# Summing the squares of five norms on GpSimd ahead of TensorE's ones-matmuls

### What does this kernel compute?

```python
def rmsnorm(x, g):
    y = x * lax.rsqrt(jnp.mean(x * x, axis=-1, keepdims=True) + EPS)
    return y * g

h = rmsnorm(r, g_mix)                       # "mix"
proj = h @ w_in                             # pooling input u, and B | C | h of the short convolution
r = r + concat(pool_mix(u), bg * conv3(cg * hv)) @ w_out
h2 = rmsnorm(r, g_ffn)                      # "ffn"
a, v = split(causal_dwconv(h2 @ w_up))      # width 3
r = r + (silu(a) * v) @ w_down
gate = sigmoid(rmsnorm(r, g_ple) @ w_ple_gate)   # "ple"
r = r + gate * (p @ w_ple_proj)
y = rmsnorm(r, g_final)                     # "fin"
```

### Which lines change?

Five norms of tile A's time are "folded": Pool adds their squared pieces in a tree, and PE multiplies what is left by the ones: one term for block 3's `mix` norm (8 terms before), two for block 4's (8 before), one each for the final norms of blocks 0, 1 and 2 (5 before, three of them sums that DVE still makes). The pieces lie in six places (`PLACE`): pieces 6 and 7 take the places that the first adds have emptied, so ACT waits there for an add and no longer for a matmul. Pool's adds stand between its other work: those of block 3 ahead of the weight loads of the second down stage, those of block 4 in the last down stage, those of the final norms between the residual adds of the gate stage, with the last three of block 2 behind the stage. PE's ones-matmuls of the folded norms come in one place each, for blocks 0 and 1 after step 4 of the next block's gate stage (after step 2 before); ACT's squares of block 4 come some steps earlier, and the PSUM banks of the sums are taken later.

```diff
--- before.py
+++ after.py
@@ -119,6 +119,20 @@
 PROJ_ORDER = (0, 1, 2, 4, 5, 6, 3, 7)
 X4S = (4, 5, 6, 7)
 GSQ = (0, 1, 2, 3, 6, 7, 0, 1)
+
+FOLDED = (("mix", 3), ("mix", 4), ("fin", 0), ("fin", 1), ("fin", 2))
+PLACE = (0, 1, 2, 3, 4, 5, 1, 3)
+GPLACE = (0, 1, 2, 3, 6, 7)
+
+ADD_SQ = {(0, 1): 1, (2, 3): 3, (4, 5): 5, (1, 3): 7}
+ADD_AFTER = {(0, 2): ((0, 1), (2, 3)), (4, 1): ((4, 5), (1, 3)), (0, 4): ((0, 2), (4, 1))}
+DVE_ADDS = ((0, 1), (2, 3), (4, 5))
+
+
+def last_adds(kind, b):
+
+    return ((0, 2), (4, 1)) if (kind, b) == ("mix", 4) else ((0, 4),)
+
 
 X_PIECE = {0: (0, 0, 1, 1, 2, 2, 3, 3), 1: (4, 4, 4, 4, 5, 5, 8, 8), 2: (6,) * 4 + (7,) * 4, 3: (11,) * 8, 4: (10,) * 8}
 
@@ -276,6 +290,8 @@
                     self.take_scr("row", S, g, keep=True)
             if t == 0 and b < 2:
                 self.hold_stat("mix", b + 1)
+            if b == 3:
+                self.hold_stat("fin", 2)
             for g in range(4):
                 self.take_banks(1, "u", b, g)
             if t == 0 and b < 2:
@@ -354,8 +370,11 @@
                         self.take_banks(len(S), "pm", S, g)
 
     def walk_gate(self, t, bi, b):
-        self.hold_stat("fin", b)
+        if b > 2:
+            self.hold_stat("fin", b)
         for oc in range(8):
+            if bi and oc == 3 and t == 0:
+                self.hold_stat("fin", TILES[t][bi - 1])
             self.take_banks(1, "gt", b, oc)
             if bi == 0 and oc == 0 and t == 0:
                 self.take_root("mix", 4)
@@ -366,7 +385,7 @@
                 self.rest_stat("ple", TILES[t][-1])
             if t == 0 and bi == 1 and oc == 7:
                 self.give_root("mix", 3)
-            if bi and oc == 2 and t == 0:
+            if bi and oc == 4 and t == 0:
                 self.take_root("fin", TILES[t][bi - 1])
                 self.rest_stat("fin", TILES[t][bi - 1])
             if bi and oc == 5 and t == 1:
@@ -497,14 +516,20 @@
 
         def sq_at(kind, b, k):
 
-            n = BN[b]
+            if (kind, b) in FOLDED:
+                return place_at(kind, b, PLACE[k])
+            if kind == "fin":
+                o = GSLOT[b] * BW
+                return GB[:, GSQ[k], o:o + BN[b]]
+            return h_at(b, k)
+
+        def place_at(kind, b, p):
+
             if (kind, b) == ("mix", 3):
-                o = k // 2 % 3 * BW
-                return GB[:, 6 + k % 2, o:o + n]
-            if kind == "fin" or (kind, b) == ("mix", 4):
-                o = (0 if kind == "mix" else GSLOT[b]) * BW
-                return GB[:, GSQ[k], o:o + n]
-            return h_at(b, k)
+                o = p // 2 * BW
+                return GB[:, 6 + p % 2, o:o + BN[b]]
+            o = (0 if kind == "mix" else GSLOT[b]) * BW
+            return GB[:, GPLACE[p], o:o + BN[b]]
 
         def norm_in(kind, b, k):
             if (kind, b) == ("mix", 4):
@@ -521,6 +546,8 @@
 
         def terms(kind, b):
 
+            if (kind, b) in FOLDED:
+                return [("sum", add) for add in last_adds(kind, b)]
             pairs = NORMS[kind, b][0]
             out = [("pair", m) for m in range(pairs)] + [("sq", k) for k in range(2 * pairs, 8)]
             if kind == "fin" and pairs:
@@ -594,7 +621,9 @@
                     if i == 0:
                         bank_free(("st", kind, b))
                         w.wait_ge(dve_done, DVE("ones"))
-                    if what == "pair" and kind == "fin":
+                    if what == "sum":
+                        w.wait_ge(pool_done, POOL("add", kind, b, *m))
+                    elif what == "pair" and kind == "fin":
                         w.wait_ge(dve_done, DVE("pair", kind, b, m))
                     elif what == "pair":
                         w.wait_ge(pool_done, POOL("pair", kind, b, m))
@@ -602,8 +631,9 @@
                         w.wait_ge(dve_done, DVE("sq", kind, b, m))
                     else:
                         w.wait_ge(act_done, ACT("sq", kind, b, m))
-                    e.matmul(stat_at(kind, b), ONES[:, :], sq_at(kind, b, 2 * m if what == "pair" else m),
-                             start=i == 0, stop=i == len(todo) - 1).then_inc(pe_done, PE.tick("one", kind, b, i))
+                    rhs = place_at(kind, b, m[0]) if what == "sum" else sq_at(kind, b, 2 * m if what == "pair" else m)
+                    e.matmul(stat_at(kind, b), ONES[:, :], rhs, start=i == 0,
+                             stop=i == len(todo) - 1).then_inc(pe_done, PE.tick("one", kind, b, i))
                     i += 1
                     if i == len(todo):
                         PE.also("stat", kind, b)
@@ -697,8 +727,8 @@
                         else:
                             for oc in ocs:
                                 group(("dn", pi, oc, S), S, unit(t, DN0[pi] + oc), nk, g_at, ready)
-                    if t == 0 and pi == 1 and gi in (1, 2):
-                        ones("mix", 3, 4)
+                    if t == 0 and pi == 1 and gi == 2:
+                        ones("mix", 3)
 
             def last_down_stage(t):
                 ready = g_ready(t, 2)
@@ -711,8 +741,6 @@
                             group(("pd", b, oc), (b,), unit(t, DN0[2] + oc), 8, g_at, ready)
                         if oc > 5:
                             ones("ple", b, 1)
-                        if t == 0 and bi == 2 and oc == 1:
-                            ones("mix", 4, 4)
 
             def gate_stage(t):
                 ready = h_ready("ple")
@@ -735,11 +763,11 @@
                                            g_at(b, 4 + k), start=k == 0, stop=k == 1)
                         ins.then_inc(pe_done, PE.tick("gp", b, oc))
                         PE.also("unit", i)
-                        if b != LASTB and oc in (5, 7):
+                        if b == 3 and oc in (5, 7):
                             ones("fin", b, 1)
                         elif b == LASTB and oc >= 3:
                             ones("fin", b, 2 if oc == 7 else 1)
-                        if bi and oc == (2, 0)[t]:
+                        if bi and oc == (4, 0)[t]:
                             ones("fin", blks[bi - 1])
 
             ones("mix", 0)
@@ -793,8 +821,13 @@
                     w.wait_ge(dve_done, DVE("r", b, k))
                 else:
                     w.wait_ge(pool_done, POOL("r", b, k))
-                if k >= 6 and (kind == "fin" or (kind == "mix" and b > 2)):
-                    if kind == "fin" and b != LASTB and k == 7:
+                if k >= 6 and (kind, b) in FOLDED:
+                    if kind == "fin":
+                        w.wait_ge(dve_done, DVE("pair", kind, b, k - 6))
+                    else:
+                        w.wait_ge(pool_done, POOL("add", kind, b, *DVE_ADDS[k - 6]))
+                elif k >= 6 and kind == "fin":
+                    if b != LASTB and k == 7:
                         w.wait_ge(dve_done, DVE("pair", kind, b, 0))
                     else:
                         w.wait_ge(pe_done, PE("one", kind, b, k - 6))
@@ -919,8 +952,10 @@
                         close("ple", blks[bi - 1])
                     for oc in range(8):
                         square("ple", b, oc)
-                        if t == 0 and bi and oc >= 4:
-                            square("mix", 4, 4 * bi + oc - 8)
+                        if t == 0 and bi == 1 and oc >= 4:
+                            square("mix", 4, oc - 4)
+                        if t == 0 and bi == 2 and oc < 4:
+                            square("mix", 4, oc + 4)
                         if bi == len(blks) - 1 and oc == 4:
                             half(blks[0])
 
@@ -944,7 +979,7 @@
                             half(blks[bi + 1])
                         if bi and oc == 0:
                             square("fin", blks[bi - 1], 7)
-                        if bi and t == 0 and oc == 2:
+                        if bi and t == 0 and oc == 4:
                             close("fin", blks[bi - 1], AF.Identity)
                         if bi and t == 1 and oc == 0:
                             close("fin", blks[bi - 1])
@@ -1298,6 +1333,19 @@
                     e.dma_start(out=WS[:, slot, 0:cols], in_=wst_d[u, :, 0:cols]).then_inc(w_landed[slot], 16)
                     sent[0] += 1
 
+            def fold(kind, b, *adds):
+
+                for p, q in adds:
+                    if (p, q) in ADD_SQ:
+                        w.wait_ge(act_done, ACT("sq", kind, b, ADD_SQ[p, q]))
+                    for before in ADD_AFTER.get((p, q), ()):
+                        if kind == "fin" and before in DVE_ADDS:
+                            w.wait_ge(dve_done, DVE("pair", kind, b, DVE_ADDS.index(before)))
+                        else:
+                            w.wait_ge(pool_done, POOL("add", kind, b, *before))
+                    e.tensor_tensor(out=place_at(kind, b, p), in0=place_at(kind, b, p), in1=place_at(kind, b, q),
+                                    op=ALU.add).then_inc(pool_done, POOL.tick("add", kind, b, p, q))
+
```

(13 more changed lines are left out.)

### What did one profiled run look like?

The page is one execution under the profiler, slowest core; times in us unless marked ns, Lnnn a source line. Parts: engine busy times, 40 slices in busy tenths (PEclk is TensorE's granted clock), DMA queues, the critical chain, the costliest instruction groups (busy, mean ns, idle before and its releaser), DMA issues.

```text
span 823.2 us, 12670 instructions; the slowest of 8 cores (822.6 to 823.2 us)
## 1 busy us (share of the span) xinstructions
PE 793.7 (96%) x4140; PEld 774.0 (94%) x4140; DVE 556.9 (68%) x821; ACT 353.0 (43%) x580; POOL 306.1 (37%) x397
## 2 busy tenths in 40 slices
PE   4899999999999999999999999999999999999994
PEld 3699999999999999999999999999999999999984
DVE  3477746877655774577755768786887876677455
ACT  2523334555203552455536564315552142355464
POOL 2110115254412442244434574224355154245442
PEclk9999999999999999999999999999999999999997
DMA  8853352354372435334355318694477967656524
GB/s 254 250 166 110 105 139 90 115 156 138 117 235 56 126 77 165 92 118 139 103 156 149 98 53 250 210 259 129 139 226 211 308 169 178 206 156 219 166 85 166
DMA packets 36062, 129.28 MB, mean 157 GB/s; under 512 B 4224, under 2 KB 6912, under 8 KB 35232
## 3 DMA queue, kind: packets, MB, share of 16 engines
q0 software_dynamic: 30928, 107.38, 44.6%
q1 hardware_dynamic: 5072, 21.10, 8.4%
HBM read 119.44 MB, written 9.88 MB: 157 GB/s over the span
## 4 chain that ended last, share of the span: by engine, by line
PE 91%; DVE 4%; ACT 1%; issue 1%; DMA 1%; POOL 0%; SPq 0%; DVEq 0%; ACTq 0%; POOLq 0%
PE PS L581 73%; PE PS L567 14%; PE PS L605 3%; DVE H L1010 2%; PE PS L734 1%; DMA R<-xT 1%; DVE R L1010 0%; PE PS L643 0%; DVE SCR L1034 0%; DVE SCR L1247 0%; ACT PS L806 0%; POOL R L1371 0%; DVE SCR L1025 0%; ACT H L801 0%; ACT PS L820 0%
## 5 line engine op out<-in xcount | busy, mean ns | idle before, releaser
L581 PE MATMUL PS<-H,WS 128*128 128x418 f32 (+3 forms) x2560 | 494.4, 351 | 2.0 <-DVE H L1010 1.3
L581 PEld LDWEIGHTS PS<-H,WS 128*128 128x128 f32 x2560 | 477.9, 188 | 9.1 <-issue 3.4
L1164 DVE SCALAR_TENSOR_TENSOR SCR<-PS,VEC,SCR 128x832 f32<-128x832 f32 (+3 forms) x288 | 247.1, 872 | 74.0 <-ACT SCR L902 57.6
L1356 POOL TENSOR_TENSOR GB<-SCR 128x832 fp32r<-128x832 f32 (+3 forms) x72 | 112.4, 1560 | 201.1 <-DVE SCR L1164 126.4
L1298 POOL DMA_DIRECT2D WS<-wst x204 | 112.0, 552 | 187.7 <-PE PS L581 109.7
L902 ACT ACTIVATE SCR<-PS,VEC 128x832 f32<-128x832 f32 (+3 forms) x144 | 125.3, 875 | 115.6 <-PE PS L581 115.4
L581 PE MATMUL PS<-GB,WS 128*128 128x416 f32 (+1 forms) x712 | 138.3, 350 | 0.0
L581 PEld LDWEIGHTS PS<-GB,WS 128*128 128x128 f32 x712 | 132.9, 188 | 0.8
L567 PE MATMUL PS<-GB,WS 128*128 128x416 f32 (+1 forms) x488 | 95.0, 350 | 0.0
L567 PEld LDWEIGHTS PS<-GB,WS 128*128 128x128 f32 x488 | 90.8, 188 | 1.0 <-issue 0.4
L1010 DVE SCALAR_TENSOR_TENSOR H<-R,VEC,PS 128x416 fp32r<-128x416 f32 (+1 forms) x104 | 61.4, 637 | 44.1 <-ACT PS L820 44.1
(11 more groups left out here) (75 smaller groups left out, 382.4 us busy)
## 6 DMA issues: line engine op xcount, KB each, us to landing
WS<-wst POOLq DMA_DIRECT2D x188, 512.0 KB, 6.0
yT<-R SPq DMA_DIRECT2D x4, 1664.0 KB, 9.7
WS<-wst POOLq DMA_DIRECT2D x16, 384.0 KB, 4.5
R<-xT SPq DMA_DIRECT2D x2, 1664.0 KB, 11.1
R<-xT SPq DMA_DIRECT2D x6, 416.0 KB, 7.9
R<-xT SPq DMA_DIRECT2D x3, 832.0 KB, 10.9
GB<-pT POOLq DMA_DIRECT2D x5, 416.0 KB, 5.2
SCR<-xT SPq DMA_DIRECT2D x1, 1664.0 KB, 14.6
```

The source lines that it names most:

```text
L581: ins = e.matmul(PS[:, homes.bank[name] + bi, 0:BN[c] + halo], lhs[:, k, :], rhs(c, k), start=k == 0, stop=k == nk - 1)
L1164: e.scalar_tensor_tensor(out=scr(A, S), in0=psv(bk, S, 2 - d, n + 2 - d), scalar=vcol(FW + 44 * (2 - d) + c), in1=scr(A, S), op0=ALU.mult, ...
L1356: e.tensor_tensor(out=g_wide(S, j - PARTS[pi][0]), in0=scr(A, S), in1=scr(V, S), op=ALU.mult).then_inc(pool_done, POOL.tick("g", j, S))
```

### How long did it take before?

| | before |
|---|---|
| median of 3 runs | 825.0 us (824.54 to 826.01) |
| the profiled execution | 825.03 us; span 823.2 us on its slowest core |
| span of the cores | 822.6 to 823.2 us |
| PE busy | 793.7 us (96%), 4140 matmuls |
| DVE busy | 556.9 us (68%) |
| ACT busy | 353.0 us (43%) |
| POOL busy | 306.1 us (37%), 397 instructions |
| chain that ended last | PE 91%, DVE 4%, ACT 1%, issue 1%, DMA 1% |
| granted TensorE clock, mean of a core | 0.992 to 0.995 |

### What was expected?

TensorE (PE), busy 96% of the span, was taken to set the time. Waits of 7.5 us against 4.8 saved gave +2.7, less some 0.7 of vanishing small waits: 827.0 us, range 820.8 to 829.5.

### What happened to the run time?

New time over old: 1.0107, so slower.

The changed kernel is slower: 833.6 to 834.0 us against 824.9 us, a ratio of 1.0107 (95% interval 1.0094 to 1.0120), so 8.8 us more.

What follows compares the result with a forecast made beforehand.

Steps and rivals of the forecast that it cites:

- 4.8 saved: On PE in tile A: 25 ones-matmuls of 0.19 us each removed from five norms, 4.8 us in all.
- 7.5 of waits: Gate stage: PE waits for Pool's last adds, 2.7 us at block 0 and 4.8 us shared between blocks 1 and 2.
- 0.7 of small waits that vanish: Some 0.7 us of small waits that PE has now should vanish in the new waits for Pool.
- PE bounds, and each matmul taken off it is worth 0.19 us: Whole kernel: PE is busy 96% of the span, so a removed matmul saves its own slot, 0.19 us.
- Slower, because Pool's queue of adds is longer than PE's way to the sum: Gate stage: adds queue with residual adds and PE waits for the last; +2.7 us before small waits vanish; chance of slower 0.50.
- The seven that the forecast counted for blocks 1 and 2: Block 2's stage: four adds before Pool's weight loads (4.3 us, less 1.4 idle), three behind (3.2); waits 4.8 us.
- At block 0: Block 0's final norm: Pool's adds, residual adds and cast run from 469.55 to 478.3; PE asks at 475.6, waits 2.7 us.
- nearly fit: Pool's adds for the first norms of blocks 3 and 4 nearly fit in gaps that Pool has there.
- After a wait PE goes on as before: PE, behind its new waits: each wait was charged its full length, with nothing added for what follows.
- The strongest case for faster, that Pool drains its queue while PE waits: Gate stage: PE's first wait delays residual adds' inputs, later waits nearly vanish; about 1 us left, some 821.2 us; faster 0.30.

### Why was the prediction right in its direction and wrong in its size?

The main cause of the measured 8.8 us is Pool's time in tile A's gate stage: the twelve adds of the three final norms come on top of residual adds and weight loads, fill it (22.9 of 25 us busy in the stretch read, 15.4 before), and slow DVE while they run. Twelve adds on data that nobody uses, put at the same places, cost 6.9 us (823.3 to 830.2), though no other engine waited for them. Folding only the first norms of blocks 3 and 4, with no adds in the gate stage, took 823.3 us (one execution) against 824.9.

The forecast was 2.0 us more: 4.8 saved, 7.5 of waits, and 0.7 of small waits that vanish. On the core that was read (core 6) the span grew by 8.5 us. The saving came; two terms failed. The waits for Pool were 10.6 us, and the lower clock behind them, some 4.5 us, was not in the sum at all. Other waits fell by 2.3 us.

- **PE bounds, and each matmul taken off it is worth 0.19 us.** Right. With the 13 matmuls of blocks 3 and 4 gone (2.5 us) and one wait of 1.3 us in place of 0.4, 1.6 us were gained.
- **Slower, because Pool's queue of adds is longer than PE's way to the sum.** Right in mechanism: PE waited 3.3, 2.7 and 3.2 us at the three final sums.
- **Waits of 7.5 us.** Too small, the first term that failed: the four waits measured 10.6 us. The three for final norms make 9.3 of it. Every add was priced at 1.08 us, the mean of Pool's adds in other stages; in the gate stage an add that began while DVE was at work on two inputs from SBUF took 1.40 to 1.46, and the twelve took 15.7 us where 13.0 were priced. The seven that the forecast counted for blocks 1 and 2 took 8.9 us for 7.5, and the waits there 5.9 for 4.8. At block 0 (3.3 for 2.7) part of the closeness was luck: Pool's queue came out as long as forecast (8.9 us for 8.7), since a shorter cast (0.29 us for 0.69) and shorter residual adds made up for most of the dearer adds, and PE came 0.4 us sooner. The fourth wait, 1.27 us for block 4's first norm, was put at nothing with "nearly fit".
- **After a wait PE goes on as before.** This was assumed without being said, and it is the second term that failed, put at nothing: behind two of the waits eight matmuls took 2.8 us where 1.7 is usual, behind the last 32 took 7.9 where 6.3 is usual, some 4.5 us in all on the core that was read (granted clock 0.57 to 0.64 of full speed, as the mean of a 4 us stretch, so partly at the lower of its two levels, 1.2 and 2.4 GHz). With 14 filler matmuls ahead of each final sum the clock stayed at 1.00 and the kernel took 830.5 to 830.8 us, 3 us less, with the first two sums no earlier.
- **The strongest case for faster, that Pool drains its queue while PE waits.** It did idle after block 0's wait, for 3.6 us in three gaps, and was full again one block later: adds, residual adds and weight loads kept it busy for 22.9 of 25 us there (15.4 before), and the later waits were 2.7 and 3.2 us.
- **What a wait tells.** The prediction treated the loss as three places where PE asks too early. Taking the sums three gate steps and one convolution group later left the kernel at 830.5 to 831.9 us (833.8 with the change): on one core PE then waited 2.3 us for work of ACT behind a residual add, 4.0 us for DVE's and ACT's work on block 4, and 3.6 us for weights that Pool issued 3.2 us later than before and that also took long to land (from none to 4.0 us on other cores). The waits moved to what stands behind Pool's adds.

How much of the loss comes through Pool's order of work, and how much through DVE's slower instructions, the runs do not separate. With the unused adds, DVE's eight scalings of block 4's input began 2.2 us later and took 3.1 us longer, and PE then waited 2.9 us for what follows from them.

### What carries over to other kernels?

Before work goes to an engine that looks idle on average (37% here), read its busy time in the stretch where the work will stand, and all that stands behind it in its program: residual adds, weight loads, and what other engines make of them. Price an added instruction by rows of that stretch with the neighbours that it will have, and add to each new wait of PE what the clock may take after it. To tell a wait that stands too early from an engine that is full, add the same work with unused results and see whether the time goes up.

### What did the runs show of the hardware?

Pool's adds and DVE's instructions with two inputs in SBUF took turns. Pool's add of 416 columns took 1.08 us alone and 1.40 to 1.46 when it began behind such a DVE instruction; one that began 0.4 us ahead of a scaling of DVE still took 1.08, and the scaling 1.09 where it takes 0.64 alone. DVE's add of two SBUF pieces took 0.58 to 1.48 us in one kernel. In the changed kernel, on core 6, DVE's eight scalings took 9.45 us, and 5.35 in the kernel with only blocks 3 and 4 folded; in the same stretch Pool's four adds took 1.43 and 3.90 us:

```profile
504.67 9.45 DVE L1045 SCALAR_TENSOR_TENSOR H<-SCR,VEC,RS 128x408 fp32r<-128x408 f32 x8
```

5.35 us and four adds of 1.08 us are 9.7, about what both took together (the last 1.0 us of a residual add of Pool also falls into this time and is not counted). The time that an engine is kept out shows here as a longer instruction, not as idle time. The Trainium skill, page "SBUF — State Buffer", section "Who interferes with whom", states that a DVE instruction with two SBUF inputs contends with a GpSimd instruction that reads SBUF, and that the port pair which the two share is an exclusive lock. These rows agree, in that the sum is about that of one after the other.

An add of Pool that reads one piece of 416 columns twice took 0.87 to 0.89 us alone, one that reads two pieces 1.07 to 1.08.

The granted clock fell behind some waits of PE and not behind others: in the changed kernel on core 4 it stayed at 1.00 after the wait of 3.4 us and fell to 0.66 and 0.57 (means of 4 us) after those of 3.0 and 3.2; on core 6 it fell after all three (3.3, 2.7 and 3.2 us; 0.63, 0.57 and 0.64).
